# Dilated keys grouped by halves, and value products that pass only the queries which can see the keys

### Which function is being tuned?

```python
C_PATTERNS = ((128, 1), (512, 4), (2048, 16))

def dilated_group(q, k, v, window, dilation):
    # position t attends t - m*dilation for m = 0..window//dilation
...
for g, (win, dil) in enumerate(C_PATTERNS):
    cq, ck, cv = c_parts[3 * g:3 * g + 3]
    qc = apply_rope(rms_norm(cq.reshape(B, S, C_HEADS, C_HD), c_qn[l, g]), cos_h, sin_h)
    kc = apply_rope(rms_norm(ck.reshape(B, S, C_HEADS, C_HD), c_kn[l, g]), cos_h, sin_h)
    o_g, lse_g = dilated_group(qc, kc, vc, win, dil)
...
wts = jax.nn.softmax(jnp.stack(lses, axis=0), axis=0)
o_c = jnp.einsum('gbsh,gbshd->bshd', wts, jnp.stack(outs, axis=0))
```

### What was edited?

The two dilated groups no longer have a block of keys each. Block 2 now holds the first 64 keys (of the tile's parity) of group 1 and the first 64 of group 2, block 3 the last 64 of each. Masks, score columns and the moves of values follow. Blocks 1 and 3 hold only keys at position 128 or later, which queries 0 to 63 of a tile (positions below 128) can't see; the products with values pass only queries 64 to 127 for these two blocks. The planner's estimate of a product with values in branch C is set to three blocks instead of four.

```diff
@@ -31,6 +31,8 @@
 N_IN = COL["gate"] + 4 * D
 assert S == 2 * P and DILATION[0] == 1 and all(d % TT == 0 and d * P >= S for d in DILATION[1:])
 C_BLOCKS = TT + C_G - 1
+C_FROM = (0, P // 2, 0, P // 2)
+assert len(C_FROM) == C_BLOCKS and S == 2 * P
 
 UC, NW = 2, 512
 RAW, RING = 4, 4
@@ -440,7 +442,8 @@
         sts, copies = list(ready_steps), list(ready_copies)
         del ready_steps[:], ready_copies[:]
         first, i = sts[0], sts[0]["i"]
-        cost = 0.109 * len(sts) * first["blocks"] + 0.25 if branch != "M" else 0.218 * first["blocks"]
+        blocks = sum(P - q0 for q0 in C_FROM) / P if branch == "C" else first["blocks"]
+        cost = 0.109 * len(sts) * blocks + 0.25 if branch != "M" else 0.218 * blocks
         pv = item("pv", "PE", cost, copies + [(values_at[v], 3.0 if values_at[v].kind == "vmove" else None) for v in vs], sts=sts,
                   first=first["first"], k=count("pv"), values=[values_at[v] for v in vs], group=group_at[i])
         unglued[branch].append(pv)
@@ -906,6 +909,10 @@
         def prob_of(st):
             return (prob_c if st["branch"] == "C" else prob)[:, st["slot"]]
 
+        def by_halves(place, g):
+
+            return place.rearrange("p (t g i) -> p g t i", t=TT, g=C_G - 1)[:, g - 1]
+
         def turned_prob_of(st):
             return turned_probs[st["branch"]][st["pt_slot"]]
 
@@ -1002,8 +1009,9 @@
                             cut = mask[:, m0:m0 + S]
                             chains.append((cut, dict(base=tt, pattern=[[-1, S]], channel_multiplier=TT), 0))
                             chains.append((cut, dict(base=P - tt, pattern=[[1, S]], channel_multiplier=-TT), 1))
-                            for c in range(m0 + S, m0 + w, P):
-                                chains.append((mask[:, c:c + P], dict(base=0, pattern=[[-1, P]], channel_multiplier=1), 0))
+                            for g in range(1, C_G):
+                                chains.append((by_halves(mask[:, m0 + S:m0 + w], g),
+                                               dict(base=0, pattern=[[-P // 2, TT], [-1, P // 2]], channel_multiplier=1), 0))
                             continue
                         cut = mask[:, m0:m0 + w]
                         chains.append((cut, dict(base=tt * P, pattern=[[-1, w]], channel_multiplier=1), 0))
@@ -1155,7 +1163,7 @@
                     of = values[a["dest"]]
                     for half in range(2):
                         for tt in range(TT):
-                            act.dma_start(v_c[half * P // 2:(half + 1) * P // 2, g, tt], of[tt::TT, half]).then_inc(v_moved[a["k"] % 2], 16)
+                            act.dma_start(v_c[(g - 1) * P // 2:g * P // 2, 1 + half, tt], of[tt::TT, half]).then_inc(v_moved[a["k"] % 2], 16)
                 elif it.kind == "loadmem":
                     if a["pv"] is not None:
                         act.wait_ge(pv_done, a["pv"].a["k"] + 1)
@@ -1273,8 +1281,9 @@
                         rest = rests[g][:, 0:P]
                         link(nc.vector.tensor_scalar(rest, dist[:, 0:P], dil // TT - 1, None, ALU.bitwise_and))
                         for tt in range(TT):
-                            m0 = MASK["C", tt][0] + S + (g - 1) * P
-                            last = nc.vector.tensor_scalar(mask[:, m0:m0 + P], rest, 0.0, NEG, ALU.not_equal, ALU.mult)
+                            m0 = MASK["C", tt][0] + S
+                            last = nc.vector.tensor_scalar(by_halves(mask[:, m0:m0 + S], g), rest.rearrange("p (t i) -> p t i", t=TT),
+                                                           0.0, NEG, ALU.not_equal, ALU.mult)
                         link(last)
                     nc.vector.memset(kr[:], 0.0).then_inc(dve_const, 1)
                 elif it.kind == "sums":
@@ -1576,7 +1585,10 @@
                             else:
                                 r0 = h % 2 * HD
                                 q, k = q_c[r0:r0 + HD, g, h // 2, qs], k_c[r0:r0 + HD, g, h // 2, ks]
-                            last = nc.tensor.matmul(ps_b[:, b, c:c + wide], q, k, start=True, stop=True)
+                            to = ps_b[:, b, c:c + wide]
+                            if branch == "C" and g:
+                                to, k = by_halves(ps_b[:, b, S:2 * S], g), k.rearrange("p (t i) -> p t i", t=TT)
+                            last = nc.tensor.matmul(to, q, k, start=True, stop=True)
                             if at_col + wide == full and n_in + side >= len(a["sts"]):
                                 last.then_inc(bank_full[b], 1)
                         at_col += wide
@@ -1602,7 +1614,7 @@
                                 pe.wait_ge(v_ready, v.a["shared"])
                     d = M_D if branch == "M" else HD
                     if branch == "C":
-                        vs = [v_c[:, 0, t2] for t2 in range(TT)] + [v_c[:, g, tt] for g in range(1, C_G)]
+                        vs = [v_c[:, 0, t2] for t2 in range(TT)] + [v_c[:, 1 + half, tt] for half in range(TT)]
                     else:
                         vs = [{"A": v_a, "B": v_b, "M": v_m}[branch][:, t2] for t2 in range(blocks)]
                     side = 1 if branch == "M" else 2
@@ -1610,8 +1622,9 @@
                         for st in sts[n_in:n_in + side]:
                             h = st["h"]
                             vh, r0, c = h // (A_H // A_KV) if branch == "A" else h, h * d % P, h * d // P * P
-                            last = nc.tensor.matmul(ps_b[r0:r0 + d, b, c:c + P], v[:, vh * d:(vh + 1) * d],
-                                                    turned_prob_of(st)[:, k * P:(k + 1) * P], start=k == 0, stop=k == blocks - 1)
+                            q0 = C_FROM[k] if branch == "C" else 0
+                            last = nc.tensor.matmul(ps_b[r0:r0 + d, b, c + q0:c + P], v[:, vh * d:(vh + 1) * d],
+                                                    turned_prob_of(st)[:, k * P + q0:(k + 1) * P], start=k == 0, stop=k == blocks - 1)
                     last.then_inc(pv_done, 1)
                 else:
                     assert False, it.kind
```

### What does the profiler show before the change?

One profiled execution on the slowest core, in us unless ns is written; L12 is line 12 of the kernel. 1 busy time (PEld: TensorE's weight loads), 2 busy tenths in 40 slices (PEclk: granted clock), 3 DMA queues, 4 the chain that ended last, 5 costly groups with the idle time before them and its releaser, 6 DMA issues.

```text
span 1180.3 us, 18491 instructions
## 1 busy us (share of the span) xinstructions
PE 1174.4 (100%) x6808; PEld 1007.7 (85%) x6808; DVE 822.2 (70%) x1319; ACT 698.0 (59%) x1114; POOL 139.9 (12%) x129
## 2 busy tenths in 40 slices
PE   9999999999999999999999999999999999999998
PEld 7888888888888899999888888888888888999897
DVE  6787989987766764454567788989876767555544
ACT  6667866655544474555476677666654445655453
POOL 6211422300000000000021123232000000000000
PEclk9999999999999999999999999999999999999999
DMA  8655446554576556565756554465545665665653
GB/s 280 197 157 157 127 140 197 160 171 129 163 211 203 182 174 190 186 190 186 205 153 200 145 155 126 140 192 168 161 139 165 179 198 177 179 194 182 194 182 105
DMA packets 127878, 204.75 MB, mean 173 GB/s; under 512 B 9206, under 2 KB 50736, under 8 KB 127792
## 3 DMA queue, kind: packets, MB, share of 16 engines
q1 hardware_dynamic: 122528, 194.64, 54.7%
q10 hardware_dynamic: 4720, 8.92, 2.5%
q0 software_dynamic: 544, 0.03, 0.0%
HBM read 200.41 MB, written 1.05 MB: 171 GB/s over the span
## 4 chain that ended last, share of the span: by engine, by line
PE 95%; DMA 2%; DVE 2%; ACT 1%; POOL 1%; issue 1%; ACTq 0%; POOLq 0%; DVEq 0%
PE ps_d L1524 23%; PE ps_d L1526 22%; PE ps_d L1525 22%; PE ps_b L1515 5%; PE ps_b L1517 5%; PE ps_b L1516 5%; PE ps_b L1579 4%; PE ps_b L1555 3%; PE ps_b L1613 3%; PE ps_b L1587 2%; DMA raw<-in_m_w_kv_dram 1%; DMA raw<-in_w_in_dram 1%; DVE w_lo L1230 1%; PE ps_d L1478 0%; POOL root L984 0%
## 5 line engine op out<-in xcount | busy, mean ns | idle before, releaser
L1230 DVE TENSOR_TENSOR w_lo<-raw,w_hi 128x1024 fp32r<-128x1024 f32 (+3 forms) x382 | 450.6, 1185 | 265.5 <-ACT w_hi L1043 264.2
L1043 ACT ACTIVATE w_hi<-raw 128x1024 fp32r<-128x1024 f32 (+3 forms) x382 | 391.8, 1027 | 371.1 <-PE ps_d L1526 282.1
L1524 PE MATMUL ps_d<-w_hi,h_hi 128*128 128x512 f32 (+3 forms) x704 | 279.5, 397 | 0.0
L1526 PE MATMUL ps_d<-w_hi,h_lo 128*128 128x512 f32 (+3 forms) x704 | 267.3, 380 | 0.0
L1525 PE MATMUL ps_d<-w_lo,h_hi 128*128 128x512 f32 (+3 forms) x704 | 266.9, 379 | 0.0
L1524 PE MATMUL ps_d<-w_hi,r_hi 128*128 128x512 f32 (+1 forms) x552 | 217.5, 394 | 0.0
L1526 PE MATMUL ps_d<-w_hi,r_lo 128*128 128x512 f32 (+1 forms) x552 | 214.1, 388 | 0.0
L1525 PE MATMUL ps_d<-w_lo,r_hi 128*128 128x512 f32 (+1 forms) x552 | 214.0, 388 | 0.0
L1526 PEld LDWEIGHTS ps_d<-w_hi,h_lo 128*128 128x128 f32 x704 | 132.3, 188 | 25.1
L1524 PEld LDWEIGHTS ps_d<-w_hi,h_hi 128*128 128x128 f32 x704 | 132.5, 188 | 24.8 <-issue 2.9
L1525 PEld LDWEIGHTS ps_d<-w_lo,h_hi 128*128 128x128 f32 x704 | 132.8, 189 | 20.5
(11 more groups left out here) (172 smaller groups left out, 1158.6 us busy)
## 6 DMA issues: line engine op xcount, KB each, us to landing
raw<-in_w_in_dram SPq DMA_DIRECT2D x150, 512.0 KB, 3.7
raw<-in_w_up_dram SPq DMA_DIRECT2D x64, 512.0 KB, 3.7
raw<-in_w_down_dram SPq DMA_DIRECT2D x64, 512.0 KB, 3.7
raw<-in_w_branch_dram SPq DMA_DIRECT2D x32, 512.0 KB, 3.8
raw<-in_m_w_kv_dram SPq DMA_DIRECT2D x16, 512.0 KB, 5.8
raw<-in_w_out_dram SPq DMA_DIRECT2D x16, 512.0 KB, 4.2
early<-in_b_gate_dram ACTq DMA_DIRECT2D x16, 256.0 KB, 4.2
raw<-in_w_in_dram SPq DMA_DIRECT2D x12, 256.0 KB, 3.5
```

The costliest lines, as they stand in the source:

```text
L1043: nc.scalar.activation(unit_in(w_hi, hi_up, u), unit_in(raw, raw_up, u), ACT.Copy).then_inc(hi_split, 1)
L1230: nc.vector.tensor_tensor(unit_in(w_lo, lo_up, u), unit_in(raw, raw_up, u), unit_in(w_hi, hi_up, u).bitcast(F32), ALU.subtract).then_inc(l ...
L1524: nc.tensor.matmul(o, hi[:, a["c"], cut], wh, start=a["first"], stop=False)
L1526: last = nc.tensor.matmul(o, lo[:, a["c"], cut], wh, start=False, stop=a["last"])
```

### What were the times without the change?

| what | before |
|---|---|
| median of 3 runs | 1180.77 us (1180.61 to 1181.14) |
| profiled execution, its own time | 1182.1 us |
| its span | 1180.3 us |
| TensorE matmuls busy | 1174.4 us, 6808 instructions |
| TensorE weight loads busy | 1007.7 us, 6808 instructions |
| VectorE busy | 822.2 us |
| ScalarE busy | 698.0 us |
| granted TensorE clock | 9 tenths or more in all 40 slices |

### Faster or slower?

About level: a run takes 0.24% less time than it did.

| what | before | after |
|---|---|---|
| median of 17 runs each | 1181.11 us (1180.53 to 1182.32) | 1178.12 us (1177.56 to 1181.49) |
| profiled execution, its own time | 1182.1 us | 1178.12 us |
| its span | 1180.3 us | 1176.3 us |
| TensorE matmuls busy | 1174.4 us | 1170.3 us |
| TensorE weight loads busy | 1007.7 us | 1005.2 us |

The ratio of the changed kernel to the one before is 0.9976, with a 95% interval of 0.9969 to 0.9984. Of 1181.1 us that is 2.8 us less, between 1.9 and 3.7 us.

The account below looks back on a forecast made before the run. TensorE was taken to bound the kernel everywhere. Short pairs in branch C's products with values were to save 2.5 to 3.5 us, the rest unchanged, reordering a microsecond or so either way: 1177.9 us, range 1176.2 to 1180.6 us.

Parts of the forecast that it names:

- The main cause: Branch C's products with values: 64 of 128 pairs pass half the queries, saving 2.5 to 3.5 us.
- It reaches the end almost one for one: Whole kernel: TensorE is 95% of the chain, so time saved in the dilated branch shortens the run almost equally.
- The size of a call: Branch C's products with values: a call of 16 instructions costs about 0.87 us, sixteen calls about 14 us.
- What might hold a short pair up: Weight loads in branch C's products with values stay as many and as wide; a short pair takes 0.055 to 0.07 us.
- The parts held to be free: Scores, masks, transposes, evictions and moves of values keep number and size; dilated scores only write two runs instead of one.
- the idle 9.5 us in 28 places: Idle time, read as before branch C's products with values: it stays at 9.5 us.
- The new order: Planner reorders after branch C's first call: a microsecond or so either way; at worst 1183 us; slower by over 0.2%: 0.10.

### Why was the prediction right?

The prediction was 1177.9 us, in a range of 1176.2 to 1180.6 us; 1178.12 us was measured. Point by point:

**The main cause: two of four blocks pass half the queries, on the engine that sets the time.** The prediction said that 64 of the 128 pairs of matmuls in branch C's products with values would fall from 0.109 us to 0.055 to 0.07 us, 2.5 to 3.5 us in all. On the chain of waits each of the 16 calls went from 1.02 to 0.82 us: 0.059 us for a short pair, and 16 x 0.20 = 3.2 us. With the short passes alone, in the order of instructions of before, the kernel took 1178.25 us, a ratio of 0.9975 (0.9967 to 0.9984). That is the whole of the measured gain (ratio 0.9976, 0.9969 to 0.9984).

**It reaches the end almost one for one.** The prediction took this from TensorE's share of the chain, 95% before. From the first to the last of these products 663.9 us became 660.6 us, 3.3 us less for 3.2 us saved in the calls. Nothing was given back later, though the calls were moved.

**The size of a call.** The prediction put a call at 0.87 us, 16 of them at 14 us, by the spacing of the starts alone. The chain has 1.02 us for it, 16.3 us for all, since starting into a call and out of it costs something as well. In the trace before the second pair starts 0.160 us after the first, the other six follow every 0.109 us, and the work behind the call starts 0.209 us after its last pair. In a call that starts at 337.57 us, the count of matmuls under way (the first of the two counts) shows the long first gap:

```profile
337.65:337.70 0.05, 0.05 (x2) 0.05 (x4) 1.00 0.43 164
337.70:337.75 0.05, 0.05 (x4) 0.05 (x5) 1.00 0.64 246
```

This step was too low by 0.15 us a call; the part was there before and after, so the difference didn't suffer. The 0.109 us for a pair came from cutting a call into 15 equal gaps of 0.054 us, and that it was right is luck: the two matmuls of a pair start 0.007 us apart, and the seven gaps between the eight pairs are 0.116 us on average, with the first one in.

**What might hold a short pair up.** The prediction named the weight loads, which stay as many and as wide, and took a short pair as 0.055 to 0.07 us for them. The runs bear this out. At 64 queries little is held up: 0.059 us against 0.054 us for exactly half. With only 32 queries passed in these blocks, which leaves contributions out of the result, a call took 0.79 us, which makes a pair 0.052 us on average; half again would have been 0.027 us. The matmuls of two such pairs start 0.028 us apart, but the loads of one pair start 0.057 us after those of the pair before, at the same moments of a call as with 64 queries. So inside a call the loads hold a pair at about 0.057 us, and the change stops just at this floor; only the last pair of a call still got shorter. The Trainium skill, "TensorE: Matmul & The Clock Gate", section "LDWEIGHTS (loading the stationary operand)", prices a load by its columns divided by 1.2, in ns; for the 64 columns of one head that is an estimate of 53 ns. The trace comes near it, with 57 ns from one pair's loads to the next; the loads of the two heads start 7 ns apart and run side by side. The same page, section "Back-to-back issue gap", also has a floor of about 25 ns for one matmul of up to 64 columns, which would make an estimate of 50 ns for a pair. The trace does not agree with that for a pair in two halves of the columns: its two matmuls start 7 ns apart, and the next pair 28 ns after the first. That it is the width of the loads which sets the 57 ns stays an inference, as no run changed it.

**The parts held to be free were free.** Putting the two dilated groups' keys together by halves, with scores written in two runs, and all queries passed, took 1181.29 us (ratio 0.9999, 0.9991 to 1.0008). The prediction also let the idle 9.5 us in 28 places before the products with values stay, and they stayed at 9.5 us; but it read them as idle time before branch C's calls, and they are idle time of the weight loads before the products of all four branches, 5.7 us of it before branch C's. The matmuls have no idle time there, so nothing hung on this reading.

**The new order.** The prediction allowed it a microsecond or so either way, and named it as the strongest way to a slower kernel (1183 us). With the new order alone and all queries passed the kernel took 1181.41 us (ratio 1.0001, 0.9992 to 1.0011): it did move the calls, the second one starting 5.93 us behind the first instead of 7.28 us, but TensorE had work to put in the gaps either way. An effect of up to about a microsecond is not excluded by that interval; there is no sign of one.

### What carries over to other kernels?

Where one engine is the chain nearly throughout, a few microseconds of its work can be forecast from the spacing of its instructions, and they arrive at the end; take the spacing from their starts in the trace, as equal gaps over a call hide its long first one and that two heads start almost together. Rows of a block that causality hides needn't be passed at all; putting keys together by position, and not by group, is what makes such rows line up, and it cost nothing here. Don't cut narrower than the floor: from 128 to 64 queries a pair gave back 0.050 us, from 64 to 32 only 0.0075 us on average, as the loads of a pair started no sooner than 0.057 us after those of the pair before.

### What did the runs show of the hardware that was not expected?

The second halving of the queries gave about a quarter of what the first would promise (0.0075 us of 0.027 us a pair), with loads busy for 0.75 us in a call at either width. It gave that at the end of a call alone: before it, the matmuls of two short pairs started 0.028 us apart, but their loads 0.057 us apart, as with 64 queries. And two profiles of kernels that do the same work up to that point can differ by a microsecond or two before it: the first product of branch C started at 258.7 us before the change, and between 257.4 and 259.5 us in the five profiles of the changed kernel and the experiments. A good part of that is there at the very start, where the first projection started between 6.72 and 8.26 us. A difference of spans has to be read behind that point.
